# Seven-product blocks of the up projection in five PSUM banks, with the second and third products interleaved

### Which function is being tuned?

```python
def causal_dwconv(x, prev, w):
    L = x.shape[1]
    xp = jnp.concatenate([prev.astype(x.dtype), x], axis=1)
    y = w[0] * xp[:, 0:L] + w[1] * xp[:, 1:L + 1] + w[2] * xp[:, 2:L + 2]
    return y, xp[:, -(CONV_W - 1):]
...
    h = x + merged @ w_o
    n2 = rmsnorm(h, norm_ffn_g)                       # D_MODEL = 2048
    a, gt = jnp.split(n2 @ w_ffn_up, 2, axis=-1)      # D_FF = 5632 columns each
    gc, ffn_new = causal_dwconv(gt, ffn_prev, ffn_conv_w)
    ff = (jax.nn.silu(gc + ffn_conv_b) * a) @ w_ffn_down
    return h + ff, conv_new, S, ffn_new
```

### What does the change do?

The starting bank of a block no longer alternates between 0 and 6: every block puts P1, P6, P5 and P3 into banks 0 and 1 and P7 and P4 into 2 and 3. Both halves of P2 go into bank 4. The last four halves run in the order P2 half 0, P3 half 0, P2 half 1, P3 half 1 in place of P2, P2, P3, P3. The work that was listed after P2 (index 5 of "under") now comes after P3's half 0; that of the other products keeps its place. There are 42 such blocks in each role, 21 of them gate blocks.

```diff
     def quad(self, kind, c2, under):
 
         b = self.next_blk()
-        x = (0, 6)[self.quads % 2]
-        self.quads += 1
-        bank = {"P1": x, "P6": x, "P5": x, "P3": x, "P7": 2, "P4": 2, "P2": 4}
-        for i, pr in enumerate(PRODS):
-            for sub in range(2):
-                self.add("ST", kind, c2, pr, sub, banks=(self.bank(bank[pr] + sub),), blk=b)
-            for it in under.get(i, ()):
+        bank = {"P1": 0, "P6": 0, "P5": 0, "P3": 0, "P7": 2, "P4": 2, "P2": 4}
+        tail = [("P2", 0), ("P3", 0), ("P2", 1), ("P3", 1)]
+        order = [(pr, sub) for pr in PRODS[:5] for sub in range(2)] + tail
+        for i, (pr, sub) in enumerate(order):
+            self.add("ST", kind, c2, pr, sub, banks=(self.bank(bank[pr] + (sub if pr != "P2" else 0)),), blk=b)
+            for it in under.get(i // 2, ()) if i % 2 else ():
                 self.add(*it)
 
     def ffn(self):
         R = self.R
-        self.quads = 0
```

### Where does the old version spend its time?

The page is one execution under the profiler, slowest core; times in us unless marked ns, Lnnn a source line. Parts: engine busy times, 40 slices in busy tenths (PEclk is TensorE's granted clock), DMA queues, the critical chain, the costliest instruction groups (busy, mean ns, idle before and its releaser), DMA issues.

```text
span 2457.1 us, 41055 instructions; the slowest of 8 cores (2441.8 to 2457.1 us)
## 1 busy us (share of the span) xinstructions
PE 2362.7 (96%) x14659; PEld 1358.4 (55%) x14748; DVE 1129.9 (46%) x2199; ACT 762.8 (31%) x1528; POOL 151.3 (6%) x285
## 2 busy tenths in 40 slices
PE   5999999999999999999999999999999999899996
PEld 3454454545555555555554477777777776344442
DVE  5525353436444232222123477776777774233223
ACT  4435454534112212100012544444444442001004
POOL 1000000000000000000000000000000000000000
PEclk9999999999999999999999999999999999999998
DMA  9423545443777566634253554454444546974345
GB/s 229 99 45 78 129 99 139 107 115 82 190 181 193 154 163 164 169 58 66 52 140 75 178 118 92 92 100 89 77 72 83 95 87 147 254 159 89 65 101 165
DMA packets 108663, 294.17 MB, mean 120 GB/s; under 512 B 10820, under 2 KB 14516, under 8 KB 104790
## 3 DMA queue, kind: packets, MB, share of 16 engines
q0 software_dynamic: 40464, 144.79, 34.0%
q1 hardware_dynamic: 67992, 146.67, 18.1%
HBM read 367.51 MB, written 68.31 MB: 177 GB/s over the span
## 4 chain that ended last, share of the span: by engine, by line
PE 88%; DMA 4%; ACT 2%; issue 2%; DVE 2%; SPq 2%; DVEq 0%; ACTq 0%
PE ps L940 58%; PE ps L951 25%; DMA a_S<-sgla 2%; DMA act_d<-a_stage 1%; DMA a_xb<-xo 1%; SPq L2285 1%; PE ps L1135 1%; PE ps L1128 1%; PE ps L1104 1%; PE ps L1115 1%; PE ps L961 1%; ACT L1269 1%; ACT a_Ao L1269 0%; PE ps L974 0%; PE ps L1112 0%
## 5 line engine op out<-in xcount | busy, mean ns | idle before, releaser
L940 PE MATMUL ps<-a_nT,ring 128*128 128x406 bf16 (+3 forms) x4224 | 756.0, 337 | 2.4 <-ACT a_ogT L1269 1.5
L940 PEld LDWEIGHTS ps<-a_nT,ring 128*128 128x128 bf16 x4224 | 406.6, 98 | 330.8 <-issue 23.3
L940 PE MATMUL ps<-ring,a_act 128*128 128x512 bf16 (+1 forms) x1725 | 363.2, 381 | 8.6 <-DMA a_act<-act_d 6.5
L2369 POOL DMA_DIRECT2D ring<-wflat x280 | 150.4, 548 | 2225.0 <-PE ps L940 1603.8
L940 PEld LDWEIGHTS ps<-ring,a_act 128*128 128x128 bf16 (+1 forms) x1760 | 163.2, 99 | 208.5 <-issue 19.5
L1591 DVE TENSOR_TENSOR a_zs<-a_zs,ps 128x512 f32<-128x512 f32 (+1 forms) x132 | 90.3, 686 | 243.6 <-PE ps L940 207.4
L951 PE MATMUL ps<-a_n2T,ring 128*128 128x305 bf16 x1344 | 189.0, 293 | 0.0
L951 PE MATMUL ps<-a_S,a_T 128*128 128x305 bf16 x1344 | 189.0, 293 | 0.0
L951 PE MATMUL ps<-a_S,ring 128*128 128x305 bf16 x1344 | 188.9, 293 | 0.0
L1597 DVE SCALAR_TENSOR_TENSOR a_S<-a_S,a_dls,ps 128x512 f32<-128x512 f32 x128 | 89.8, 743 | 201.7 <-PE ps L1128 181.8
L951 PEld LDWEIGHTS ps<-a_S,ring 128*128 128x128 bf16 x1344 | 131.0, 98 | 44.2
(11 more groups left out here) (148 smaller groups left out, 2160.5 us busy)
## 6 DMA issues: line engine op xcount, KB each, us to landing
ring<-wflat POOLq DMA_DIRECT2D x272, 512.0 KB, 7.7
a_S<-sgla SPq DMA_DIRECT2D x64, 512.0 KB, 5.7
o_glas<-a_S SPq DMA_DIRECT2D x64, 512.0 KB, 3.7
a_xb<-xo SPq DMA_DIRECT2D x9, 1024.0 KB, 11.4
a_z<-xo SPq DMA_DIRECT2D x9, 1024.0 KB, 15.6
h_d<-a_z SPq DMA_DIRECT2D x9, 1024.0 KB, 6.0
a_zs<-h_d SPq DMA_DIRECT2D x36, 256.0 KB, 15.1
act_d<-a_stage SPq DMA_DIRECT2D x30, 304.0 KB, 8.9
```

Source lines behind the costliest of these rows:

```text
L940: ins = pe.matmul(ps[p0:p0 + M, b, 0:N], lhsT=lhs(kc), rhs=rhs(kc), start=kc < split, stop=kc >= kcn - split)
L2369: pool.dma_start(out=C.ring[:, s * SLOT + c0:s * SLOT + c1], in_=src[:, c0:c1]).then_inc(S.w[s], 16)
```

### How long did it take before?

| what | value |
|---|---|
| measured, 3 runs | 2457.99, 2830.04, 2861.3 us (median 2830.04) |
| the profiled execution's own time | 2458.45 us |
| its span on the slowest core (core 2, role a) | 2457.1 us |
| spans of the 8 cores | 2441.8 to 2457.1 us |
| TensorE matmul busy | 2362.7 us (96%) |
| VectorE busy | 1129.9 us (46%) |
| ScalarE busy | 762.8 us (31%) |
| 1300 to 1900 us (output projection's end and up stage): TensorE, VectorE, ScalarE busy | 597.20, 396.84, 257.08 of 600 us |
| granted TensorE clock in that stretch | 1.00 |

### What did the forecast say?

The prediction took TensorE to bound the kernel where the change acts. It summed 2458 + 21 (gate-block waits) + 2 (P2's bank) = 2481 us and stated 2480 us, 2465 to 2494 in 8 of 10 cases.

### Faster or slower?

Slower: a run takes 0.72% more time than it did.

The changed kernel takes 2474.62 us (median of 4 runs, 2471.86 to 2476.2). Its ratio to the kernel before is 1.0072, with a 95% interval of 1.0058 to 1.0086; on 2458 us that is 14 to 21 us, 17.7 in the middle. The clock has no part in the change: on core 2 the mean granted clock was 0.992 before and 0.993 after, and the median matmul of P7 and P3 took 293 ns in both.

A forecast was written before the change was run, and what follows sets the result against it.

The forecast's parts named there:

- wait behind a gate block: Next block's P1 half 1 waits for ScalarE's copy of P3's second half, behind the first tap: 1.0 us, 21 times, 21 us.
- TensorE bounds the stage: Up stage: between two blocks TensorE's matmuls follow one another without a gap, and most other work hides under them.
- P2's halves in one bank: P2's second half needs its first half's bank: about 0.3 us left, nearly no stall; 2 us added for 42 blocks.
- An activation block is harmless: At an activation block's end ScalarE's copy of P3 takes 0.43 us, within the 1.04 us of a half: no wait.
- VectorE and the snapshots shift along and add nothing: After the delayed products, VectorE and the later snapshots shift with TensorE and add 0 us.
- The counter-case: ScalarE copies P3's second half before the tap, or mis-timed slack swallows 1 us: stays at 2458 us; no separate chance given.

### Why the prediction had the cause right and two terms of its sum too large

The forecast added to 2458 us one wait of 1.0 us behind each of 21 gate blocks and 2 us of small waits on the single bank of P2 (P1 to P7 are the seven half-size products of a block). That makes 2481 us, and 2480 was stated. The kernel took 2474.62 us; the ratio of 1.0072 (1.0058 to 1.0086) is 17.7 us, 14 to 21. The steps that failed are sizes: the wait behind a gate block measured 0.89 us (role a) and 0.93 us (role b) and not 1.0, and the small waits on P2's bank came to 0.2 us (role a) and 0.7 us (role b) and not to 2. Both errors go the same way, so no luck made up for either.

**The main cause, as it was measured.** Every block now starts in banks 0 and 1, so the first product of an activation block needs the banks that the last product of the gate block has just filled. ScalarE must copy that product out, and the first tap of the conv stands ahead of the second copy in its order. On core 2 the tap started at 1517.55 and ran 1.68 us, the copy ended at 1519.54, and TensorE, which could have gone on at 1518.80, went on at 1519.69. This wait came 21 times. It lengthened the up stage of core 2 from 611.4 to 630.2 us, by 18.8, and 21 times 0.89 us is 18.7. With nothing but the starting bank fixed in the kernel before, the stage took 630.3 us. With the new order and P2's single bank kept, but alternating banks, it took 611.5 us.

**TensorE bounds the stage: right.** In the kernel before, TensorE never waited for a copy there, and each us of new waiting came out as a us of the stage.

**P2's halves in one bank, at 2 us for 42 blocks: too large.** In role a P2's half 1 started on time in all blocks but one, where it was 0.20 us late; in role b it was 0.27, 0.05 and 0.31 us late in three blocks. With the shift of a few ns in every block the stage pays 0.2 and 0.7 us for it, the same in all three kernels that have the new order.

**An activation block is harmless: right.** With no tap ahead of it the copy took 0.43 us from 1533.52 on, and the next block had started on time, 1.05 us after P3's half 1.

**The wait behind a gate block: right in its place and its chain, 0.1 us too long.** The forecast put the copy's end 0.8 us after the due time of P1's half 1 and rounded that and the release up to 1.0 us. Measured were 0.74 us to the copy's end and 0.15 us more to the first matmul, 0.89 us together. The tap began 0.21 us ahead of P1, as forecast; but the copy began 0.09 us before the tap's row ended (1519.14 against 1519.23), and the release was shorter than the 0.2 us allowed. That is 18.7 us and not 21, and with the small waits it accounts for the excess over the stage's 18.8 us.

**VectorE and the snapshots shift along and add nothing: right for this kernel.** In both roles P6 followed P7 as closely as before. Role b's 20.3 us are 19.6 at P1's half 1, where its wait is 0.93 us (due at 1716.30, started at 1717.23), and 0.7 at P2's half 1. But the step holds only because TensorE was late as well. Where the long wait was taken away and the new order kept, by alternating banks, the later snapshots cost role b 3.7 us.

**The counter-case was that ScalarE copies P3 before the tap.** It was the true condition, but the plan doesn't list it so. With the tap listed behind P3, in the same five banks, the wait for the copy disappeared and the kernel took 1.0030 of before (1.0007 to 1.0053), the stage 615.8 us on core 2. The cost didn't vanish, since two taps in a row (3.24 us) then stand ahead of P1's snapshot and P6 waits 0.20 us for it.

In the Trainium skill, the page Perfetto Trace Analysis, section Optimizing Tensor Performance, asks that independent matmul groups rotate through different PSUM banks, so that evacuating one overlaps the next group's matmuls. This case's traces agree (0.89 us lost at each gate block's end when the rotation stopped) and show the condition: without rotation an activation block lost nothing, as its copy came within one half product of 1.04 us. The same page of the Trainium skill, section Optimization Strategy, says that a gap that keeps repeating on the engine that should be saturated can mean too little PSUM for the next tile. Here 21 equal gaps came indeed when the buffers were cut, but these gaps went with the same five banks when the reader's order was changed, and 4.4 of the 18.8 us came back in another place.

What stays open is how the ratios of about 1.003 of the two other kernels (alternating banks; tap behind P3) divide among the roles. With alternating banks the interval reaches from 3 to 11 us; role b's stage, 4.4 us longer, lies in it and role a's, 0.1 us longer, does not. With the tap behind P3 it reaches from 2 to 13 us and holds both 4.4 and 8.7 us.

### What carries over to other kernels?

When a PSUM bank is reused, count the time from its last matmul to its next first one, and set against it not the copy's own length but everything that its engine has ahead of that copy, with what those steps wait for in turn. Here a copy of 0.4 us in a slot of 1.04 us was fine at one block's end and cost 0.9 us at the other. If banks are to be saved, list the copies that free them ahead of the work that nobody waits for soon, and look again at which release has become the tight one.

For a change of under 1%, compare the length of the changed stage on the same core: on the four cores of a role it agreed within 0.2 us, and so it did between kernels that should be alike there (611.4 and 611.5 us), while the whole span of a core moved by several us for other reasons.

### What did the runs show of the hardware?

From the end of ScalarE's copy to the start of the matmul that waited for it passed 0.15 us (1519.54 to 1519.69 on core 2, about 1717.08 to 1717.23 on core 1), the same in all 21 blocks. Where P6 waited for P1's first snapshot, in the kernels with alternating banks and with the tap behind P3, it was 0.25 us, again in all 21; why it is longer there was not tested.

A weight load that was released a little late did not delay its matmul. In the changed kernel on core 1 the loads of two halves in a row start 0.94 us apart, but the third 1.02 us after the second, as it waits for P2's bank:

```profile
1711.49 0.92 PEld L949 LDWEIGHTS ps<-b_n2T,ring 128*128 128x128 bf16 x8
1712.43 0.91 PEld L949 LDWEIGHTS ps<-b_S,ring 128*128 128x128 bf16 x8
1713.45 0.83 PEld L949 LDWEIGHTS ps<-b_n2T,ring 128*128 128x128 bf16 x8
```

Their matmuls start at 1711.61, 1712.54 and 1713.48, evenly spaced: the load normally leads its matmul by 0.12 us and here by 0.03, so the lead swallowed the delay. The drain of the bank ended at 1713.33 (start 1712.90, 0.43 us long), 0.15 us before the matmul, so there was nothing left to spare in role b. In the three of 42 blocks where the drain came later still, the matmul was 0.05 to 0.31 us late.
